# Decoder layer with product-key experts on one core: the lower weight parts of the last 24 blocks of the first expert stage made in two halves, TensorE waiting for each half

## The chip, the cores and the metric

The kernel runs on one core of a Trainium2 chip. The metric is the device time in microseconds (us) from the first to the last instruction, as the median of several runs. The engines are TensorE (PE; its weight loads PEld stand apart), VectorE (DVE), ScalarE (ACT), GpSimd (POOL) and SyncE (SP, which here only issues transfers).

## The reference, cut to what matters

The layer is an attention part followed by an expert part. The change lies in the expert part, for 256 tokens of 2048 values and 16384 experts, of which each token uses 8 x 16:

```python
def peer(h, w_query, sub_keys, expert_u, expert_v):
    q = (t @ w_query).reshape(n_tok, PEER_HEADS, 2, PEER_HALF)
    s = jnp.einsum('thcd,hcnd->thcn', q, sub_keys)
    v1, i1 = lax.top_k(s[:, :, 0], PEER_TOPK)
    v2, i2 = lax.top_k(s[:, :, 1], PEER_TOPK)
    ...
    gate = jax.nn.softmax(best, axis=-1)
    ...
        u_sel = expert_u[ec]
        a = jax.nn.gelu(jnp.einsum('cd,chkd->chk', tc, u_sel), approximate=False)
        w = (gc * a)
        return jnp.einsum('chk,chkd->cd', w, expert_v[ec])
```

## The kernel before, in words

The kernel does not gather all chosen experts. For 192 tokens (`TD`) it multiplies with every expert and zeroes the unchosen ones by the gate; for the other 64 tokens (`TS`) it gathers the chosen rows.

**Two parts of a weight.** Each float32 weight is used as the sum of a rounded upper part (`whi`, a copy made by ACT) and the rest, the lower part, which DVE makes as weight minus upper part. The inputs are split in the same way (`zhi`, `zlo`).

**First expert stage.** `B_U` = 128 blocks of 1 MB of `expert_u` come in one after the other into three slots (`load_block`, SP). For block b, ACT makes the upper part (`hi_block`, L435), DVE the lower part (`lo_block`, L441), and PE works in `expert_block`: 16 matmuls of 384 columns with the upper part (L749), then 16 of 192 columns with the lower part (L752). The lower part lies in one of two places, so its name in the profile is `wlo` for even blocks and `xr` for odd ones. PE waits for `hi_done` ahead of L749 and for `lo_done` ahead of L752; `lo_done` counts two for each block. SP waits for the same count before it loads a new block into the slot. Blocks 4 to 127 run in a loop on PE, while DVE's and ACT's work is written out block by block.

**DVE's other work in this stage.** In the pass of block n, DVE adds up the products of block n-1 (`expert_sum`, L1488), does up to two steps of other work (`step`) and only then makes the lower part of block n+1. The steps are the choice of the 16 best experts of each head (L1390 to L1427, which ends at about block 106) and `row_product` (L1434), the product of a gathered row of `expert_u` with the 64 tokens' inputs. Where these stand is set by a table:

```python
def row_at(n):
    if n < 46:
        return 6 + n * 22 // 5
    if n < ROWS:
        return 207 + (n - 46) * 27 // 10
```

A pass has two steps, so rows 46 to 63 are multiplied in blocks 103 to 126, one in every 1.35 blocks. `row_product` waits until its row has come in (`row_in`).

**POOL** works through one list (`gather`, L1097, and the scatter of gates, L1102) in the order of the same steps; it waits for DVE only where a row's buffer (three in a ring) is still in use. After its last scatter it waits for all of them and loads the first gates (L1137), which DVE multiplies in (`gate_weights`, L1478) and ACT and DVE split (`weight_hi`, L1036 and L1037; `weight_lo`, L1483) for the second stage.

**Second expert stage.** 128 blocks of `expert_v` run in the same way (`value_block`, L770), followed by the sum over gathered rows and the output.

Of the kernel before, what the change touches and what calls it, by code (L numbers as in the profile page):

```python
# [29 lines left out]
ALU = mybir.AluOpType  # L30
# [5 lines left out]
KC = D // P  # L36
# [20 lines left out]
B_BRANCH, B_OUT, B_QUERY, B_U, B_V = KC, KC, HEADS, NK, NK  # L57
# [106 lines left out]
def hybrid_layer(nc, stream, u_cols, u_rows, v_rows, x_t, params, consts, h1_rows, gates_at, out):  # L164
    with ExitStack() as ctx:
# [3 lines left out]
        def sem(name):  # L169
            return ctx.enter_context(nc.semaphore(name))  # L170
# [10 lines left out]
        def bank(b, a=0, w=512):  # L181
            return psum[:, b * 512 + a:b * 512 + a + w]
# [137 lines left out]
        lows = [wlo.rearrange("p (z n) -> p z n", z=2), z_sparse]  # L320
# [6 lines left out]
        u_blocks, v_blocks = (t.rearrange("(c p) n -> c p n", p=P) for t in (u_cols, v_rows))  # L327
        TURN = 15
        ROUTES = 2 * HEADS
        BEFORE = 12  # L330

        def route_at(t, m):
            n = t * 8 + m
            return n * 3 // 4 - BEFORE if t < 2 else 1 + (n - 16) * TURN // 8
# [6 lines that stand above are left out]
            return 2 * B_U + 8 + (n - ROWS) * (2 * B_V - 20) // ROWS  # L341

        def gather_at(n):
            return max(row_at(n) - 8, row_at(n - RING) + 1) if n >= RING else -BEFORE

# [6 lines left out]
        def row_loads(n):  # L352
            s = row_buffer(n)
            return 16 * (n // RING + 1 if n < ROWS else (ROWS + RING - 1 - s) // RING + (n - ROWS) // 2 + 1)

        ROUTE_STEPS = {m: [(t, k) for t in range(ROUTES) for k in range(8) if route_at(t, k) == m]
                       for m in range(-BEFORE, 2 * B_U)}
        GATE_STEPS = {route_at(t, 7) + 3: t for t in range(ROUTES)}
        ROW_STEPS = {row_at(n): n for n in range(2 * ROWS)}
# [9 lines left out]
        def f(ap):  # L369
            return ap.bitcast(F32)  # L370
# [4 lines left out]
        hi_done, lo_done, half_done = sem("hi_done"), sem("lo_done"), sem("half_multiplied")  # L375
# [61 lines left out]
        def lo_block(dve, b):  # L437
            dve.wait_ge(hi_done, 2 * F_U + 2 * b + 2)
            dve.wait_ge(half_done, 2 * F_U + 2 * b - 2)
            halves = [t.rearrange("p (z n) -> p z n", z=2) for t in (slots[b % 3], f(whi[:, b % 2 * D:(b % 2 + 1) * D]))]  # L440
            nc.vector.tensor_tensor(lows[b % 2], *halves, ALU.subtract).then_inc(lo_done, 2)  # L441

        @block.sync
        def _(sp):
# [79 lines left out]
        def _(pe):  # L524
# [72 lines left out]
            with pe.Fori(0, HEADS) as i:  # L597
# [8 lines left out]
                for p in range(PER_HEAD):  # L606
# [30 lines left out]
                    if p in (5, 6):  # L637
                        j, b = p - 5, (7, 5)[p - 5]
# [6 lines left out]
                    if p in (7, 8):  # L645
                        j, b = p - 7, (3, 4)[p - 7]
# [91 lines left out]
            def low(q, c):  # L738
                return lows[q % 2][:, c // 8, c % 8 * P:(c % 8 + 1) * P]

            def expert_block(base, b, q):
                hi_w, at = whi[:, q % 2 * D:(q % 2 + 1) * D], U_BANKS[q]
                if b in (2, 3):
                    pe.wait_ge(scores_sb, HEADS)
                else:
                    pe.wait_ge(bank_free, base + b + 1 - (2 if b > 3 else 0))
                pe.wait_ge(hi_done, base * 2 + 2 * b + 2)
                for c in range(KC):
                    mm(bank(at, 0, 2 * TD), hi_w[:, c * P:(c + 1) * P], z_all[:, :, c, 0:TD // TS, :], start=c == 0, stop=False)  # L749
                pe.wait_ge(lo_done, base * 2 + 2 * b + 2)  # L750
                for c in range(KC):
                    last = mm(bank(at, 0, TD), low(q, c), zhi[:, c, 0:TD // TS, :], start=False, stop=c == KC - 1)  # L752
                last.then_inc(half_done, 2)

            for b in range(4):
                expert_block(F_U, b, b)
                if b == 0:
                    head_scores(HEADS - 1)
            with pe.Fori(0, B_U // 4 - 1) as i:
                for q in range(4):  # L760
                    expert_block(i * 4 + F_U, 4 + q, q)
# [44 lines left out]
        def _(act):  # L806
# [220 lines left out]
            def route_helps(n):  # L1027
                for t in range(2, ROUTES):
                    if t > 2 and n == max(0, route_at(t, 0) // 2 - 2):
                        route_scores(t)  # L1030
                    if n == route_at(t, 5) // 2 + 1:
                        route_gates(t)
# [39 lines left out]
        def _(pool):  # L1072
# [47 lines left out]
            pool.wait_ge(rows_out, 16)  # L1120
            for m in range(-BEFORE, 2 * B_U):
                for n in range(ROWS):
# [21 lines left out]
        def _(dve):  # L1144
# [345 lines left out]
            for n in range(B_U):  # L1490
                if n:
                    expert_sum(n - 1)
                step(2 * n)
                step(2 * n + 1)
                if n < B_U - 1:
                    lo_block(dve, n + 1)
                if n == B_U - 2:
                    gate_weights(0)
            weight_lo(0)
            expert_sum(B_U - 1)  # L1500
            lo_block(dve, B_U)
            gate_weights(1)
            for c in range(B_V):
                n = B_U + c
                step(2 * n)
                if c < B_V - 2:
                    gate_weights(c + 2)
                step(2 * n + 1)
                if c < B_V - 1:
                    weight_lo(c + 1)  # L1510
                    lo_block(dve, n + 1)
                if c == B_V - 4:
                    dve.wait_ge(acc_moved, 16)
                    V.tensor_tensor(res[TS:P, :], res[TS:P, :], acc[TS:P, :], ALU.add).then_inc(sparse_out, 1)
# [84 lines left out]
```

## Time and profile before

| what | value |
|---|---|
| time, median of 3 runs | 2035.23 us (2028.74 to 2038.39) |
| profiled execution: its time, its span | 2037.99 us, 2036.2 us |
| PE, DVE, ACT, POOL busy, share of the span | 97%, 81%, 56%, 34% |
| granted clock of TensorE, mean over the span | 0.994 |
| first expert stage in the profiled execution | from about 830 to 1437.7 us |
| second expert stage | from 1437.7 us to the end |

The busy shares are means over stages with different limits, and a PE that is 97% busy is not a PE at its peak. What bounds a stage is read from what its engines wait for. The profiled execution is a run of its own, near the upper end of the three.

### The profile page before, as it was taken

The page shows a single profiled execution, that of the slowest core. Times are in us where ns is not written, and L with a number is a line of the kernel's source. Part 1 is how long each engine was busy: PE and PEld are TensorE (multiplying, and loading weights), DVE is VectorE, ACT ScalarE, POOL GpSimd, SP SyncE. Part 2 cuts the span into 40 slices and gives each one's busy share as a digit, 9 for nine tenths or more (in the row PEclk, how much of TensorE's full clock was granted, in tenths as well). Part 3 has the DMA queues.
Part 4 walks back from the last instruction along what each step waited for, and adds up shares of the span by engine and source line. Part 5 has one row for each costly group of instructions (what it writes and reads, how often), then busy time and mean ns, then how long its engine had stood idle before and what let it go on. Part 6 is the DMA issues. An engine that isn't in the chain of part 4 may idle for free. (4 is left out here: it accounts for less than half of the span.)

```text
span 2036.2 us, 32512 instructions
## 1 busy us (share of the span) xinstructions
PE 1978.6 (97%) x11640; PEld 1747.7 (86%) x11640; DVE 1657.6 (81%) x2323; ACT 1141.5 (56%) x1636; POOL 684.5 (34%) x352
## 2 busy tenths in 40 slices
PE   6999999999999999999999999998999999999998
PEld 4999889988988887999999999998777777777776
DVE  6765676567677657999999999987888888888896
ACT  5665566556577535556656565654555555555454
POOL 2000000000000000688888888888222222222220
PEclk9999999999999999999999999998999999999999
DMA  5555545555545554899999999999999999999997
GB/s 182 187 185 196 185 157 179 189 196 166 176 153 186 172 178 165 301 323 322 326 319 319 323 329 330 350 364 338 320 389 370 364 378 375 382 360 387 370 381 232
DMA packets 137568, 565.28 MB, mean 278 GB/s; under 512 B 44240, under 2 KB 52304, under 8 KB 88112
## 3 DMA queue, kind: packets, MB, share of 16 engines
q1 hardware_dynamic: 87456, 415.36, 56.7%
q0 software_dynamic: 49920, 147.33, 21.4%
q10 hardware_dynamic: 144, 2.10, 0.3%
q8 instruction: 12, 0.20, 0.0%
q14 instruction: 36, 0.29, 0.0%
HBM read 547.18 MB, written 16.88 MB: 277 GB/s over the span
## 5 line engine op out<-in xcount | busy, mean ns | idle before, releaser
L429 DVE TENSOR_TENSOR wlo<-raw,whi 128x1024 fp32r<-128x1024 f32 x242 | 293.8, 1223 | 162.3 <-PE psum L555 106.5
L749 PE MATMUL psum<-xr,whi 128*128 128x384 f32 x2048 | 383.6, 339 | 0.0
L551 PE MATMUL psum<-xr,whi 128*128 128x512 f32 x1408 | 365.0, 401 | 9.0 <-DVE xr L1302 5.4
L770 PE MATMUL psum<-whi,xr 128*128 128x512 f32 x1536 | 370.1, 390 | 2.3 <-DVE xr L1483 1.0
L749 PEld LDWEIGHTS psum<-xr,whi 128*128 128x128 f32 x2048 | 354.0, 190 | 0.2
L770 PEld LDWEIGHTS psum<-whi,xr 128*128 128x128 f32 x1536 | 288.0, 188 | 65.4 <-ACT whi L435 2.2
L435 ACT ACTIVATE whi<-raw 128x2048 fp32r<-128x2048 f32 x169 | 322.7, 1909 | 26.4 <-DMA raw<-v_rows 20.5
L551 PEld LDWEIGHTS psum<-xr,whi 128*128 128x128 f32 x1408 | 254.6, 190 | 59.5 <-issue 6.4
L1097 POOL DMA_INDIRECT arena<-v_rows,small x64 | 139.5, 2180 | 403.6 <-DVE arena L1448 402.9
L422 ACT ACTIVATE whi<-raw 128x1024 fp32r<-128x1024 f32 x244 | 248.9, 1053 | 36.3 <-PE psum L555 18.4
L1102 POOL DMA_INDIRECT gates<-small x96 | 214.3, 2233 | 29.3 <-issue 29.3
L1097 POOL DMA_INDIRECT arena<-u_rows,small x64 | 102.1, 1596 | 340.9 <-DMA small<-arena 320.1
L1102 POOL DMA_INDIRECT gates<-arena x96 | 205.3, 2139 | 29.3 <-issue 29.3
L441 DVE TENSOR_TENSOR wlo<-raw,whi 128x2048 fp32r<-128x2048 f32 x84 | 192.2, 2288 | 26.2 <-issue 21.5
L441 DVE TENSOR_TENSOR xr<-raw,whi 128x2048 fp32r<-128x2048 f32 x86 | 196.7, 2287 | 16.0 <-issue 15.3
L555 PEld LDWEIGHTS psum<-xr,wlo 128*128 128x128 f32 x1408 | 192.0, 191 | 16.5 <-DVE wlo L429 2.1
L555 PE MATMUL psum<-xr,wlo 128*128 128x256 f32 x1408 | 197.0, 283 | 0.0
L1036 ACT ACTIVATE xr<-arena 128x192 fp32r<-128x192 f32 x128 | 46.7, 365 | 253.5 <-PE psum L770 249.2
L1047 ACT ACTIVATE arena<-psum 128x192 f32<-128x192 f32 x128 | 42.4, 331 | 243.2 <-PE psum L752 243.1
L435 ACT ACTIVATE whi<-arena 128x2048 fp32r<-128x2048 f32 x85 | 162.4, 1910 | 12.0 <-DMA arena<-v_rows 9.5
L1086 POOL DMA_DIRECT2D gates<-arena x8 | 11.5, 1433 | 443.7 <-ACT arena L911 443.7
L1434 DVE CUSTOM_DVE_ANT_0 arena<-psum,arena 128x2048 f32<-128x2048 f32 x64 | 146.2, 2284 | 11.7 <-DMA arena<-u_rows,small 11.0
(242 smaller groups left out, 3101.3 us busy)
## 6 DMA issues: line engine op xcount, KB each, us to landing
raw<-stream SPq DMA_DIRECT2D x244, 512.0 KB, 3.3
raw<-v_rows SPq DMA_DIRECT2D x85, 1024.0 KB
raw<-u_cols SPq DMA_DIRECT2D x84, 1024.0 KB
arena<-v_rows SPq DMA_DIRECT2D x43, 1024.0 KB
arena<-u_cols SPq DMA_DIRECT2D x42, 1024.0 KB
gates<-arena POOLq DMA_DIRECT2D x8, 1536.0 KB, 9.5
small<-gates SPq DMA_DIRECT2D x62, 192.0 KB, 8.2
arena<-x_t SPq DMA_DIRECT2D x4, 544.0 KB, 6.6
```

Of the source, the lines that this page charges most:

```text
L422: nc.scalar.activation(whi[:, s * HALF:(s + 1) * HALF], raw[:, s * HALF:(s + 1) * HALF], ACT.Copy).then_inc(hi_done, 1)
L429: nc.vector.tensor_tensor(wlo[:, k % 2 * HALF:(k % 2 + 1) * HALF], raw[:, s * HALF:(s + 1) * HALF], f(whi[:, s * HALF:(s + 1) * HALF]), AL ...
L435: nc.scalar.activation(whi[:, b % 2 * D:(b % 2 + 1) * D], slots[b % 3], ACT.Copy).then_inc(hi_done, 2)
L441: nc.vector.tensor_tensor(lows[b % 2], *halves, ALU.subtract).then_inc(lo_done, 2)
L551: mm(bank(b), whi[:, s * HALF + c * P:s * HALF + (c + 1) * P], both[c], start=start and c == 0, stop=False)
L555: last = mm(bank(b, 0, T), wlo[:, s * HALF + c * P:s * HALF + (c + 1) * P], hi[c], start=False, stop=stop and c == 7)
L749: mm(bank(at, 0, 2 * TD), hi_w[:, c * P:(c + 1) * P], z_all[:, :, c, 0:TD // TS, :], start=c == 0, stop=False)
L770: last = mm(at[:, (b * 4 + j * 2 + n) * 512:(b * 4 + j * 2 + n + 1) * 512], weights, src, start=begin, stop=end, skip_group_check=True)
L1036: A(Whi[q], one_weight(chunk), ACT.Copy)
L1097: pool.indirect_dma_start(got[s], None, table, bass.IndirectOffsetOnAxis(sparse_row[:, h:h + 1].bitcast(U32), 0)).then_inc(row_in[s], 16)
L1102: pool.indirect_dma_start(every, bass.IndirectOffsetOnAxis(at.bitcast(U32), 0), gate, None, compute_op=ALU.add).then_inc(scattered[b], 16)
L1434: V.tensor_tensor_reduce(out=got[s], in0=x_rows, in1=got[s], scale=1.0, scalar=0.0, op0=ALU.mult, op1=ALU.add, accum_out=dots[:, n:n + 1]) ...
```

## The change

`lo_block` makes the lower part of blocks 104 to 127 by two instructions of 1024 columns in place of one of 2048; each adds one to `lo_done`. In `expert_block`, PE now waits for the first count of the block ahead of the first eight lower matmuls, and for the second ahead of the other eight. This wait is in the code of all 128 blocks; where a block's lower part is still made at once, both counts come with the one instruction. The waits of ACT and SP are as they were.

```diff
@@ -327,6 +327,7 @@
         ROUTES = 2 * HEADS
+        LO_SPLIT = B_U - 24
         BEFORE = 12
@@ -438,7 +439,11 @@
             halves = [t.rearrange("p (z n) -> p z n", z=2) for t in (slots[b % 3], f(whi[:, b % 2 * D:(b % 2 + 1) * D]))]
-            nc.vector.tensor_tensor(lows[b % 2], *halves, ALU.subtract).then_inc(lo_done, 2)
+            if LO_SPLIT <= b < B_U:
+                for z in range(2):
+                    nc.vector.tensor_tensor(lows[b % 2][:, z], *(t[:, z] for t in halves), ALU.subtract).then_inc(lo_done, 1)
+            else:
+                nc.vector.tensor_tensor(lows[b % 2], *halves, ALU.subtract).then_inc(lo_done, 2)
@@ -747,8 +752,10 @@
-                pe.wait_ge(lo_done, base * 2 + 2 * b + 2)
+                pe.wait_ge(lo_done, base * 2 + 2 * b + 1)
                 for c in range(KC):
+                    if c == KC // 2:
+                        pe.wait_ge(lo_done, base * 2 + 2 * b + 2)
                     last = mm(bank(at, 0, TD), low(q, c), zhi[:, c, 0:TD // TS, :], start=False, stop=c == KC - 1)
```

On DVE, this is the place around blocks 122 and 123 before the change (ISA is the row product, which the profile calls CUSTOM_DVE_ANT_0):

```order
L1434 ISA arena,small<-psum,arena 128x2048 [waits expert_rows_in1]
L1434 ISA small 128x1
L441 TENSOR_TENSOR wlo<-arena,whi 128x2048 [waits half_multiplied,hi_done]
L1488 TENSOR_TENSOR arena<-psum,arena 128x192 [waits x_lo_products,half_multiplied]
L1434 ISA arena,small<-psum,arena 128x2048 [waits expert_rows_in2]
```

And the same place of the changed kernel, where seven lines more in the file shift the line numbers:

```order
L1441 ISA arena,small<-psum,arena 128x2048 [waits expert_rows_in1]
L1441 ISA small 128x1
L444 TENSOR_TENSOR wlo<-arena,whi 128x1024 [waits half_multiplied,hi_done]
L444 TENSOR_TENSOR wlo<-arena,whi 128x1024
L1495 TENSOR_TENSOR arena<-psum,arena 128x192 [waits x_lo_products,half_multiplied]
L1441 ISA arena,small<-psum,arena 128x2048 [waits expert_rows_in2]
```

The lower part still stands behind the row product, and only the one instruction has become two.

On PE, this is one block in the loop before the change, the even kind:

```order
L747 REGISTER_ALU [waits bank_free]
L749 MATMUL psum<-xr,whi 128x384 [waits hi_done]
L749 MATMUL psum<-xr,whi 128x384 x15
L752 MATMUL psum<-xr,wlo 128x192 [waits lo_done]
L752 MATMUL psum<-xr,wlo 128x192 x15
L746 REGISTER_ALU
```

And one block in the loop of the changed kernel:

```order
L752 REGISTER_ALU [waits bank_free]
L754 MATMUL psum<-xr,whi 128x384 [waits hi_done]
L754 MATMUL psum<-xr,whi 128x384 x15
L755 REGISTER_ALU
L759 MATMUL psum<-xr,wlo 128x192 [waits lo_done]
L759 MATMUL psum<-xr,wlo 128x192 x7
L759 MATMUL psum<-xr,wlo 128x192 [waits lo_done]
L759 MATMUL psum<-xr,wlo 128x192 x7
L751 REGISTER_ALU
```

The second half of the lower matmuls has a wait of its own, and a register instruction that works out its count has come in ahead of the first.

## Rows read from the trace of the kernel before

**Rows 1.** Waits of PE in the first expert stage: total us, times, longest us.

```profile
PE psum L752 <- DVE wlo L441: 9.1, 9, 3.6
PE psum L752 <- DVE xr L441: 3.2, 5, 1.5
```

**Rows 2.** Timeline of PE, blocks 104 to 127: start, us, instruction, idle before.

```profile
1318.15 2.03 PE L752 MATMUL psum<-xr,wlo 128*128 128x192 f32 x16 [0.41 <-DVE wlo L441]
...
1324.48 2.03 PE L752 MATMUL psum<-xr 128*128 128x192 f32 x16 [1.49 <-DVE xr L441]
...
1330.92 2.97 PE L749 MATMUL psum<-xr,whi 128*128 128x384 f32 x16
1333.73 1.92 PE L752 MATMUL psum<-xr 128*128 128x192 f32 x16
1335.49 2.97 PE L749 MATMUL psum<-xr,whi 128*128 128x384 f32 x16
...
1377.11 2.05 PE L752 MATMUL psum<-xr,wlo 128*128 128x192 f32 x16 [2.06 <-DVE wlo L441]
1378.98 4.54 PE L749 MATMUL psum<-xr,whi 128*128 128x384 f32 x16
...
1409.94 3.73 PE L752 MATMUL psum<-xr,wlo 128*128 128x192 f32 x16 [3.56 <-DVE wlo L441]
1413.46 4.38 PE L749 MATMUL psum<-xr,whi 128*128 128x384 f32 x16
...
1435.98 1.93 PE L752 MATMUL psum<-xr 128*128 128x192 f32 x16
1437.74 0.65 PE L770 MATMUL psum<-whi,xr 128*128 128x512 f32 x2
```

**Rows 3.** Timeline of DVE ahead of the waits of blocks 104, 105, 116 and 122.

```profile
1315.81 2.29 DVE L441 TENSOR_TENSOR wlo<-arena,whi 128x2048 fp32r<-128x2048 f32 x1
...
1322.14 2.28 DVE L441 TENSOR_TENSOR xr<-raw,whi 128x2048 fp32r<-128x2048 f32 x1
...
1372.55 2.29 DVE L1434 CUSTOM_DVE_ANT_0 arena<-psum,arena 128x2048 f32<-128x2048 f32 x1 [3.95 <-DMA arena<-u_rows,small]
...
1405.38 2.29 DVE L1434 CUSTOM_DVE_ANT_0 arena<-psum,arena 128x2048 f32<-128x2048 f32 x1 [5.55 <-DMA arena<-u_rows,small]
1407.59 0.08 DVE L1434 DVE_READ_ACCUMULATOR2_ANT small<- 128x1 f32 x1
1407.59 2.29 DVE L441 TENSOR_TENSOR wlo<-arena,whi 128x2048 fp32r<-128x2048 f32 x1
1409.80 0.35 DVE L1488 TENSOR_TENSOR arena<-psum,arena 128x192 f32<-128x192 f32 x1
```

**Rows 4.** Waits of POOL in the first expert stage, as in rows 1.

```profile
POOL gates L1102 <- issue: 58.5, 192, 0.3
...
POOL arena L1097 <- DVE small L1434: 2.8, 4, 1.9
```

**Rows 5.** Groups of DVE instructions by form: line, form, count, busy us, mean ns.

```profile
L429 DVE TENSOR_TENSOR wlo<-raw,whi 128x1024 fp32r<-128x1024 f32 x242 | 293.8, 1223 | 162.3 <-PE psum L555 106.5 <-PE psum L541 52.5 <-DVE small L1415 1.0
...
L441 DVE TENSOR_TENSOR wlo<-raw,whi 128x2048 fp32r<-128x2048 f32 x84 | 192.2, 2288 | 26.2 <-issue 21.5 <-ACT whi L435 4.0
```

**Rows 6.** Busy us by stretch: PE, PEld, DVE, ACT, POOL; granted clock, DMA share, GB/s.

```profile
1300.00:1325.00 25.00, 23.09 (x159) 22.46 (x159) 24.52 (x37) 15.24 (x19) 20.38 (x10) 1.00 0.99 366
1325.00:1350.00 25.00, 25.00 (x179) 25.00 (x179) 23.61 (x22) 12.51 (x17) 21.95 (x11) 1.00 1.00 369
...
1409.90:1413.40 3.50, 3.46 (x16) 3.47 (x17) 3.50 (x4) 0.00 (x0) 2.94 (x2) 0.50 1.04 377
```

**Rows 7.** Timeline of ACT at the end of the first expert stage.

```profile
1435.91 0.24 ACT L1037 ACTIVATE xr<-arena 128x64 fp32r<-128x64 f32 x1
```

**Rows 8.** Busy us in a stretch of the second expert stage, columns as in rows 6.

```profile
1500.00:1600.00 100.00, 100.00 (x440) 77.57 (x439) 86.89 (x79) 51.51 (x66) 27.55 (x12) 1.00 0.98 368
```

**Rows 9.** Largest wait of PE's weight loads in the second expert stage.

```profile
PEld psum L770 <- ACT whi L435: 2.2, 3, 0.9
```

## The prediction

> **What bounds the kernel now.** I read first what PE waits for in the first expert stage, because the change can only give back waits for the lower part. The chain of waits is short: PE waits 12.3 us for lower parts in 608 us [rows 1], of 2036. Then PE's timeline shows where. From block 104 on, it is idle ahead of L752 four times: 0.41, 1.49, 2.06 and 3.56 us, together 7.5 us. Between these it runs without a gap, one block in 4.57 us (1330.92 to 1335.49) [rows 2]. Counting back from the last L752 at 1435.98, one block per row, the four are blocks 104, 105, 116 and 122. So 20 of the 24 blocks have no wait to give back; these can only lose.
>
> Next, what made DVE late there. In blocks 104 and 105 it was DVE itself: it was busy for 24.52 of 25 us [rows 6]. In 116 and 122 it was not: DVE stood 3.95 and 5.55 us in front of the row product, until a gathered row had landed, and the lower part was queued behind that product [rows 3]. The rows come from POOL, whose gaps are nearly all its own 0.3 us between two instructions (192 times ahead of scatters); for DVE it waited 2.8 us in the whole stage [rows 4]. So late rows come by POOL's clock, hardly by PE's or DVE's. The transfers are loaded to 0.99 and 1.00 meanwhile [rows 6].
>
> Last, who takes over a gain. The second expert stage has PE busy for 100 of 100 us [rows 8], and the largest group of waits of its weight loads is 2.2 us [rows 9]: a time won at its start is mostly kept to the end.
>
> **The change, part by part.**
>
> *One late block.* Take block 122, and count from the start of its lower part, 1407.59 [rows 3]. Before, the instruction ends at 2.29 and PE starts 0.06 later, at 2.35 (1409.94). The 16 matmuls hold PE until the next upper part starts, 1.87 us later at the full clock (block 116: 1377.11 to 1378.98) [rows 2]. That is 4.22 us in all. After, the first half ends at 1.22 (the mean of L429, the same operation on 1024 columns [rows 5]) and PE starts at 1.28. Its eight matmuls take half of 1.87, 0.94 us, so it stands at the second wait at 2.22. The trace has no two such halves in a row, but L1488 starts 2.21 us behind the start of an L441 whose record is 2.29 long [rows 3]: the next instruction starts 0.08 us before the record ends. So the second half ends at 1.14 + 1.22 = 2.36, PE goes on at 2.42 and is done at 3.36. The block gains 4.22 - 3.36 = 0.86 us. If the halves do not overlap, the second ends at 2.44 and the gain is 0.78; if PE had no second wait, it would be 1.07. I take 0.86, since the overlap is seen on the same instruction.
>
> *Block 104* gains its 0.41 us: the second half is done at about 1318.2, and PE, which came at 1317.74, needs it at 1318.7. *Blocks 105 and 116* gain 0.86 each.
>
> *Where the gains go.* The sum of the four would be 0.41 + 3 x 0.86 = 3.0 us. But a PE that comes 1.27 us earlier out of block 105 meets the row of block 116 at the same time as before, and waits 1.27 us longer for it: what it wins there is given back, and only the 0.86 us by which it starts earlier on that block's lower part remain. The same happens again at block 122. So what is left at the end is the gain of the last late block, 0.86 us, not the sum. The idle times ahead of 116 and 122 come to 2.06 + 1.27 - 1.07 = 2.3 us and 3.56 + 0.86 - 1.07 = 3.4 us, about what they were.
>
> *The clock.* Behind the two long waits PE runs at the lower of its two levels: granted 0.50 at 1409.9 to 1413.4 [rows 6], that is 1.2 in place of 2.4 GHz. Three parts are longer for it: 4.54 and 4.38 for 2.97, and 3.73 for 2.03 [rows 2], together 1.57 + 1.41 + 1.70 = 4.7 us. As the idle times ahead stay what they were, I count none of it as won. Behind the 1.49 us wait of block 105 there is no such slowdown, so if block 116 waited only about that long, 1.57 us could come back.
>
> *Cost on DVE.* 24 instructions become 48. A pair costs 2 x 1.223 - 2.288 = 0.158 us more by the records [rows 5], or 0.08 less with the overlap: 24 x 0.08 = 1.9 us, at most 3.8. It is hidden by DVE's own slack: from 1325 to 1350 it is busy for 23.61 of 25 us [rows 6], which leaves 1.39 us in 5.5 blocks, or 0.25 per block. In blocks 104 and 105 there is no slack, and they cost up to 0.3 us, which the wait at 116 swallows. SP's loads leave as much later, at most 0.16 us, with three slots in front of it.
>
> The Trainium skill speaks against such a split: "VectorE: DVE Perf Modes", section on the TRN2 errata, says that a large tile pays a fixed latency once and small tiles pay it for each, and gives some 150 cycles, an estimate of 0.156 us at its 0.96 GHz. By that rule alone the change would cost 24 x 0.156 = 3.7 us of DVE. The difference of the two means agrees in size; that the whole of it falls on the path is the rival DVE below.
>
> *Cost on PE.* A wait and half a register instruction more in each block, 128 times, with nothing to give back in 104 of them. The nearest row is the existing wait for `lo_done` when it is already met. L749's 16 matmuls have starts (2.97 - 0.34) / 15 = 0.175 us apart (0.34 us being the modelled length of the last), so the last starts 2.63 behind the first; L752 starts 2.81 behind it [rows 2], again 0.18 us later. A met wait costs between 0 and 0.01 us, 128 of them 0 to 1.3 us. I take 0.
>
> *Sum.* 0.86 - 0 - 0 = 0.9 us less. Against the profiled execution that is 2037.99 - 0.9 = 2037.1; that execution lies 2.8 us above the median, from which the forecast is made: 2035.23 - 0.9 = **2034.3 us**. The three runs of before lie 9.7 us apart, so 0.5% (10.2 us) is about what a measurement can tell from no change.
>
> **Rivals.**
>
> *Waits add up.* Rows might follow DVE's pace after all (POOL did wait for it four times), and then all four gains stay: 3.0 us, or 4.6 with the slowdown behind block 116 gone. But the second stage cannot start before its first weight is split: ACT's L1037 ended at 1436.15 and PE came at 1437.74 [rows 7, 2]. This comes from POOL's last scatters, so a lead beyond 1.6 us is lost again, unless these come earlier too: 2033.6, at the most 2030.6.
>
> *All of it.* If rows came in time by chance and both slowdowns went, 7.5 + 4.7 = 12.2 us would be gone: 2023. The change does not touch POOL's list, so there is little for it.
>
> *DVE bound.* All 24 pairs cost 0.16 us on the path: +3.8 - 0.9 = +2.9, so 2038. It needs a DVE without slack over all 24 blocks; rows 6 show that only as far as 1325.
>
> *PE held by its second wait* (the other side). The place is the middle of L759 in all 128 blocks. At 0.01 us it is +1.3 - 0.9 = +0.4 (2035.6). It decides from 0.08 us per block (10.2 us), eight times what the existing wait costs; then 2045. Against it is that two waits per block already pass without a gap.
>
> *Nothing done* is excluded as far as the order goes: 24 pairs and the waits are there. But the rows may land so that no block is late, and then the gain is 0.
>
> **Chances and range.** Last late block alone, or less: 0.62. Waits add up: 0.20. All of it: 0.04. DVE bound: 0.09. PE held: 0.05, of which most over 10.2 us. With the scatter of the runs, whose median of three may lie some 3 us off on either side: faster by over 0.5% 0.06, same 0.89, slower 0.05. The range goes from 2027.5 (the largest sum of waits that add up, 2030.6, less 3) to 2040 (DVE bound, 2038, plus 2).
>
> **What would show it.** Right: L444 comes 48 times at about 1.22 us, its pairs starting about 1.14 apart; L759 shows in late blocks a first wait that is shorter by about 1.07 for the same lateness of the row, and a second one of about 0.2 us; blocks that wait for nothing still take 4.57 us; the two halves never hold L1495 or the next row product back for long. Late rows again precede the longest waits, and PE's lead at 1437 is about 1 us. Wrong: a block of 4.65 us or more without a wait (PE held); waits of PE in blocks between 106 and 115 that had none (DVE bound); or rows that land earlier relative to the end of the stage, by which the whole sum of waits, not the last one, would be gone.

## The result and the profile after

The changed kernel takes 2023.86 us (2022.94 to 2026.39, 4 runs), beside 2035.15 us before (2028.74 to 2038.39) on the same chip: a ratio of 0.9942, 95% interval 0.9924 to 0.9959. It is 11.3 us faster; forecast were 0.9, and a range that ended at 2027.5. On another chip, in a later set of runs, the changed kernel took 2028.55 us beside 2034.82, a ratio of 0.9963 (0.9950 to 0.9976). So the two medians gain 11.3 and 6.3 us, and the intervals go from about 5 to 15 us. On each chip the profiled execution of the changed kernel was the fastest of its set.

From the page of the changed kernel:

```profile
span 2021.1 us, 32660 instructions
...
PE 1972.0 (98%) x11640; PEld 1742.5 (86%) x11640; DVE 1658.1 (82%) x2347; ACT 1141.1 (56%) x1636; POOL 665.7 (33%) x352
```

The span is 15.1 us shorter. 1.0 us of it is gone before the first expert stage, whose first matmul starts at 825.87 in place of 826.89, and 2.6 us lie in the second, which took 586.3 us in place of 588.9 from its first matmul to its last. In the profiles of the runs below that length lies between 586 and 591 us, without relation to the gain. The rest, 11.4 us, is the first expert stage, all of it from block 104 on (11.6 us; up to there it took 0.2 us more). This is PE's timeline there:

```profile
1313.94 2.97 PE L754 MATMUL psum<-xr,whi 128*128 128x384 f32 x16
1316.75 1.92 PE L759 MATMUL psum<-xr,wlo 128*128 128x192 f32 x16
1318.51 2.98 PE L754 MATMUL psum<-xr,whi 128*128 128x384 f32 x16
1322.57 2.27 PE L759 MATMUL psum<-xr 128*128 128x192 f32 x16 [1.08 <-DVE xr L444]
1324.68 2.96 PE L754 MATMUL psum<-xr,whi 128*128 128x384 f32 x16
...
1370.40 2.97 PE L754 MATMUL psum<-xr,whi 128*128 128x384 f32 x16
1373.21 1.92 PE L759 MATMUL psum<-xr,wlo 128*128 128x192 f32 x16
1374.97 2.97 PE L754 MATMUL psum<-xr,whi 128*128 128x384 f32 x16
...
1400.65 1.92 PE L759 MATMUL psum<-xr,wlo 128*128 128x192 f32 x16
...
1425.28 0.64 PE L777 MATMUL psum<-whi,xr 128*128 128x512 f32 x2
```

Block 104 waits no longer. Block 105 waits 1.08 us and a little in its middle (its 16 matmuls are recorded with 2.27 us in place of 2.03). Blocks 116 (1373.21) and 122 (1400.65), which waited 2.06 and 3.56 us [rows 2], do not wait at all, and the three slow parts at them are gone: L754 takes 2.97 us, and the granted clock, the first of the last three figures here, is 1.00 in these stretches, where it was 0.50 from 1409.9 to 1413.4 [rows 6]:

```profile
1350.00:1400.00 50.00, 50.00 (x352) 50.00 (x352) 46.25 (x50) 28.00 (x34) 41.36 (x26) 1.00 1.06 402
1400.00:1425.00 25.00, 25.00 (x179) 25.00 (x178) 21.33 (x25) 13.18 (x19) 9.36 (x8) 1.00 0.99 373
```

From the first matmul of block 104 to the second stage it is 111.3 us (1313.94 to 1425.28); before, it was 123.0 (1314.76 to 1437.74). At 4.57 us each, 24 blocks need 109.7.

So at blocks 116 and 122 PE did not gain by starting on a first half; the lower parts there were no longer late. DVE has no wait for a gathered row any more, in the whole stage. Its longest group of waits there before was this (total us, times, longest us):

```profile
DVE arena L1434 <- DMA arena<-u_rows,small: 11.0, 4, 5.5
```

The longest of the changed kernel are these:

```profile
DVE arena L1495 <- ACT arena L1054: 4.6, 7, 1.8
DVE xr L444 <- ACT whi L436: 2.3, 3, 0.9
```

The rows came in time because POOL issued them earlier. This is the gather of the row that block 116 waited for, before (its product could start at 1372.55 only [rows 3]) and of the changed kernel (product at 1367.36, without a wait):

```profile
1364.80 0.99 POOL L1097 DMA_INDIRECT arena<-u_rows,small  x1 [0.30 <-issue]
```

```profile
1352.54 1.19 POOL L1104 DMA_INDIRECT arena<-u_rows,small  x1 [0.31 <-issue]
```

POOL's groups of instructions between 1313 and 1420 us (count | busy us, mean ns of one | idle before), before:

```profile
L1102 POOL DMA_INDIRECT gates<-small x31 | 73.1, 2357 | 9.5 <-issue 9.5
L1097 POOL DMA_INDIRECT arena<-u_rows,small x15 | 22.1, 1473 | 4.6 <-issue 4.3 <-DVE small L1434 0.3
```

And of the changed kernel:

```profile
L1109 POOL DMA_INDIRECT gates<-small x33 | 55.9, 1695 | 10.1 <-issue 10.1
L1104 POOL DMA_INDIRECT arena<-u_rows,small x15 | 24.0, 1601 | 6.9 <-DVE small L1441 3.5 <-issue 3.4
```

A scatter takes 1.695 us in the mean in place of 2.357; a gather takes a little more, 1.601 in place of 1.473. The last scatter starts at 1405.38, before at 1422.28. What made scatters longer shows in the timeline, when DVE's and POOL's rows are laid side by side. Before the change:

```profile
1345.54 2.28 DVE L1434 CUSTOM_DVE_ANT_0 arena<-psum,arena 128x2048 f32<-128x2048 f32 x1
1346.52 1.00 POOL L1097 DMA_INDIRECT arena<-u_rows,small  x1 [0.30 <-issue]
...
1347.75 2.29 DVE L441 TENSOR_TENSOR xr<-raw,whi 128x2048 fp32r<-128x2048 f32 x1
1347.83 3.65 POOL L1102 DMA_INDIRECT gates<-small  x1 [0.30 <-issue]
...
1407.43 1.56 POOL L1102 DMA_INDIRECT gates<-small  x1 [0.30 <-issue]
```

After it:

```profile
1314.96 2.36 DVE L444 TENSOR_TENSOR wlo<-arena,whi 128x1024 fp32r<-128x1024 f32 x2
1315.43 2.16 POOL L1109 DMA_INDIRECT gates<-small  x1 [0.30 <-issue]
1317.23 0.35 DVE L1495 TENSOR_TENSOR arena<-psum,arena 128x192 f32<-128x192 f32 x1
...
1321.29 2.35 DVE L444 TENSOR_TENSOR xr<-raw,whi 128x1024 fp32r<-128x1024 f32 x2
```

The gather at 1346.52 lies inside a row product and takes 1.00 us. The scatter at 1347.83 begins just behind the start of a lower part and ends at 1351.48, 1.44 us after that lower part ended (1350.04). In the changed kernel the scatter at 1315.43 ends at 1317.59, 1.41 us after the end of the *first* half (1314.96 + 1.22 = 1316.18). A scatter that meets no such instruction takes 1.54 to 1.57 us in this stretch. So does one that starts first: that of 1407.43 starts 0.16 us ahead of the lower part of block 122 (1407.59 [rows 3]) and takes 1.56.

### The profile page after: what moved, and what is told of

The parts are those of the page before. It is cut to its first block and busy times, and to the rows that moved or that the text cites. A ratio compares the mean times of both kernels' runs of the same rounds, so it can differ in the third digit from the quotient of the medians.

```text
span 2021.1 us, 32660 instructions
## 1 busy us (share of the span) xinstructions
PE 1972.0 (98%) x11640; PEld 1742.5 (86%) x11640; DVE 1658.1 (82%) x2347; ACT 1141.1 (56%) x1636; POOL 665.7 (33%) x352
## 5 line engine op out<-in xcount | busy, mean ns | idle before, releaser
L754 PE MATMUL psum<-xr,whi 128*128 128x384 f32 x2048 | 380.7, 337 | 0.0
L754 PEld LDWEIGHTS psum<-xr,whi 128*128 128x128 f32 x2048 | 351.0, 188 | 0.2
L1109 POOL DMA_INDIRECT gates<-small x96 | 192.4, 2004 | 29.3 <-issue 29.3
L446 DVE TENSOR_TENSOR wlo<-raw,whi 128x2048 fp32r<-128x2048 f32 x76 | 173.9, 2288 | 23.2 <-issue 19.5
L446 DVE TENSOR_TENSOR xr<-raw,whi 128x2048 fp32r<-128x2048 f32 x78 | 178.4, 2287 | 17.6 <-issue 16.7
L1455 DVE SCALAR_TENSOR_TENSOR arena<-arena,small 128x2048 f32<-128x2048 f32 x64 | 150.1, 2346 | 0.0
```

The lines of the kernel that those rows point to most:

```text
L1109: pool.indirect_dma_start(every, bass.IndirectOffsetOnAxis(at.bitcast(U32), 0), gate, None, compute_op=ALU.add).then_inc(scattered[b], 16)
L1455: V.scalar_tensor_tensor(acc, got[s], dots[:, k:k + 1], acc, ALU.mult, ALU.add).then_inc(row_used, 1)
```

## Theories and experiments

**Theory A.** An indirect transfer of POOL (a gather or a scatter) that starts while DVE runs an instruction with both inputs in SBUF, the on-chip memory, is held until that instruction ends. Each lower part could hold it for nearly its 2.29 us; halves let it in after 1.22. So POOL's list runs faster, rows land in time, and the waits and the slowdowns behind them go. **Theory B**, the one for which the change was made: PE starts each late block on its first half. A third possibility is that the shifted instructions or another rhythm of DVE did it.

The Trainium skill has a rule behind theory A: "SBUF — State Buffer", section "Who interferes with whom", says that a DVE instruction with two SBUF inputs contends with a GpSimd instruction that reads SBUF. The same page of the Trainium skill, in "Summary: rules for kernel authors", adds that the second one to issue is blocked until the first has finished. The rows above agree where DVE comes first: a scatter ends 1.4 us after the lower part that it met, and the row product, with one input in PSUM (the memory that TensorE writes to), holds nothing. Where POOL comes first they show no such wait: 104 of the 127 lower parts that L441 made in this stage started while a gather or a scatter was running, and the longest of these took 2.294 us, beside a mean of 2.29.

In the runs below, ratios are to the kernel before, on the same chip. The length of the last 24 blocks is that from the first upper matmul of block 104 to the second stage, in the profiled execution (before 123.0, changed 111.3).

### 1. DVE's halves alone

```diff
-                pe.wait_ge(lo_done, base * 2 + 2 * b + 1)
+                pe.wait_ge(lo_done, base * 2 + 2 * b + 2)
                 for c in range(KC):
-                    if c == KC // 2:
-                        pe.wait_ge(lo_done, base * 2 + 2 * b + 2)
```

> DVE makes the lower parts of blocks 104 to 127 in halves as in the changed kernel, but PE waits for both halves at once as before. Theory A (opening for POOL: an indirect transfer of POOL is held while DVE runs an instruction with both inputs in SBUF, and halves let it in earlier, so that rows land earlier): the whole gain stays but for the one wait at block 105, so 10 to 11.5 us faster than before; scatters and gathers of the last 24 blocks take about 1.6 us each as after the change, not 2.1; no wait of PE at blocks 116 and 122. Theory B (early start of PE on the first half): the gain is gone, within 1 us of before.

2026.14 us, ratio 0.9947 (0.9929 to 0.9965), 9.5 us; last 24 blocks 112.1 us; scatters 1.705 us. The gain is there without PE's new waits, but for 0.8 us in the last 24 blocks. Theory B falls.

### 2. PE's waits alone

```diff
-            if LO_SPLIT <= b < B_U:
-                ...
-            else:
-                nc.vector.tensor_tensor(lows[b % 2], *halves, ALU.subtract).then_inc(lo_done, 2)
+            nc.vector.tensor_tensor(lows[b % 2], *halves, ALU.subtract).then_inc(lo_done, 2)
```

> Only PE's code has the two waits; DVE makes each lower part by one instruction. Theory A: as before, within 2 us, with POOL's instructions about 2.1 us each from 1350 to 1400 and waits of PE at late rows again. Theory B says the same, since nothing starts earlier; a theory that the gain comes from the shifted instructions of PE says about 11 us faster.

2035.78 us, ratio 0.9999 (0.9985 to 1.0012); scatters 2.328 us, and DVE again waits for rows:

```profile
DVE arena L1436 <- DMA arena<-u_rows,small: 11.5, 5, 3.7
```

The waits of PE, and the code that they shift, cost nothing and bring nothing that these runs can show (the interval is 3 us to either side).

### 3. Two pieces, the first nearly whole

```diff
-                for z in range(2):
-                    nc.vector.tensor_tensor(lows[b % 2][:, z], *(t[:, z] for t in halves), ALU.subtract).then_inc(lo_done, 1)
+                for n in (slice(0, 960), slice(960, 1024)):
+                    nc.vector.tensor_tensor(lows[b % 2][:, :, n], *(t[:, :, n] for t in halves), ALU.subtract).then_inc(lo_done, 1)
```

PE waits for both, as in 1.

> 24 pairs again and one wait of PE, but the two pieces have 1920 and 128 columns, so that the first holds DVE for 2.15 of 2.29 us. Theory A: POOL is held nearly as long as before and gets the opening only behind 2.1 us; most of the gain is lost, 0 to 4 us faster than before. A theory that it is the additional DVE instruction or the longer pair (another timing of DVE against the rest) says about 11 us faster, as with halves.

2033.23 us, ratio 0.9986 (0.9973 to 0.9999). POOL's groups in the same stretch as above:

```profile
L1107 POOL DMA_INDIRECT gates<-small x33 | 72.9, 2208 | 10.0 <-issue 9.7 <-DVE small L1439 0.3
L1102 POOL DMA_INDIRECT arena<-u_rows,small x15 | 23.5, 1568 | 4.6 <-issue 4.6
```

As many DVE instructions as in 1, and the gain is 2.4 us, not 9.5: scatters are still 2.208 us long, and one row is late by 4.85 us. It is not the number of instructions; it is how long one holds POOL.

### 4. The same length, one input in PSUM

```diff
-                for z in range(2):
-                    ...
+                rows = x_rows.rearrange("p (z n) -> p z n", z=2)
+                nc.vector.tensor_tensor(lows[b % 2], halves[0], rows, ALU.subtract).then_inc(lo_done, 2)
```

> The lower parts of blocks 104 to 127 are made by one instruction of 2048 columns as before, but its second input is the 2048 columns of token rows that lie in PSUM, in place of the upper part; so these 24 lower parts hold other values, and the length of the instruction is the same. Theory A: with one input in SBUF, POOL is not held at all; its instructions take 1.0 and 1.55 us, rows land earlier than after the change, 9 to 12 us faster than before. If the length of DVE's instruction alone mattered, or only the halves, no gain: within 2 us of before.

This kernel leaves out the subtraction of the upper part in 24 blocks, so it shows times only: 2026.74 us, ratio 0.9950 (0.9932 to 0.9969), 8.9 us; last 24 blocks 112.0 us. POOL's groups and two rows of its timeline with DVE's:

```profile
L1107 POOL DMA_INDIRECT gates<-small x33 | 53.4, 1617 | 10.1 <-issue 10.1
L1102 POOL DMA_INDIRECT arena<-u_rows,small x15 | 14.9, 994 | 19.2 <-DVE small L1439 17.4 <-issue 1.8
```

```profile
1354.27 2.29 DVE L444 TENSOR_TENSOR wlo<-raw,psum 128x2048 fp32r<-128x2048 f32 x1
1354.88 0.99 POOL L1102 DMA_INDIRECT arena<-u_rows,small  x1 [0.30 <-issue]
```

DVE's instruction is 2.29 us long, as before the change, and writes the same place. POOL runs in the middle of it for its bare 0.99 us. The scatters' mean of 1.617 holds one of 3.63 us that started at 1312.34, under the last lower part made the old way; the other 32 and all gathers lie at 1.57 us or below. So what holds POOL is the second input in SBUF, not the length and not the output. This settles theory A. POOL is even freer than with halves, and waits 17.4 us for buffers instead; the time is that of 1, because no row is late in either.

### 5 and 6. The last 12 and the first 12 of the 24 blocks

```diff
-        LO_SPLIT = B_U - 24
+        LO_SPLIT = B_U - 12
```

> As the changed kernel, but only the last 12 blocks (116 to 127) in halves. Theory A (POOL held by DVE): POOL falls behind from block 105 on as before the change, so the row of block 116 is still late, with an idle time of PE of 1 to 2 us there; from there POOL catches up, and the wait of 3.6 us at block 122 goes. 5 to 9 us faster than before. If a late row were a matter of the last blocks alone, the whole gain, 11 us.

```diff
-            if LO_SPLIT <= b < B_U:
+            if LO_SPLIT <= b < B_U - 12:
```

> The complement of the run with the last 12: only blocks 104 to 115 in halves, blocks 116 to 127 by one instruction each. Theory A (POOL held by DVE, its lag building up from block 105 on): POOL is not behind at block 116, so the first late rows go; its lag builds up again in the last 12 blocks, over half the length. 6 to 11 us faster than before, more than the 3 us of the last 12 blocks alone. If what counts were only which lower parts near the waits at 116 and 122 are cut, the last 12 would have won more than the first 12.

The last 12: 2031.00 us, ratio 0.9979 (0.9969 to 0.9990), 3.0 us and not the 5 to 9 expected. The first 12, on another chip: 2027.69 us, ratio 0.9960 (0.9945 to 0.9974), 7.1 us. The waits of DVE for rows, first of the last 12, then of the first 12:

```profile
DVE arena L1441 <- DMA arena<-u_rows,small: 8.3, 4, 4.1
```

```profile
DVE arena L1441 <- DMA arena<-u_rows,small: 4.3, 1, 4.3
```

The order is as theory A has it: POOL's lag builds up from block 105 on, and preventing it in the first 12 blocks is worth more than shortening it afterwards. Before the change, the time from the end of a row's gather to its product fell from 16.7 us (gather of 1309.91) to 6.8 (that of 1364.80). How much more the first 12 are worth is not shown: the ratios come from two chips and their intervals overlap, and in the profiled executions the last 24 blocks take 116.9 and 115.9 us, only 1.0 us apart. That halves would let POOL catch up once it is behind was wrong: four rows were still late.

### 7. All blocks in halves

```diff
-        LO_SPLIT = B_U - 24
+        LO_SPLIT = 1
```

> As the changed kernel, but blocks 1 to 127 in halves. Theory A: POOL's instructions are shorter in the whole stage, but rows were not late before block 104, so nothing is won there; DVE, which sets the pace up to block 105, pays 0.06 to 0.08 us more for each of some 100 blocks. 3 to 8 us slower than the changed kernel, 3 to 8 us faster than before. If shorter holds of POOL were worth something everywhere, or PE's earlier start were, faster than the changed kernel.

2031.12 us, ratio 0.9988 (0.9977 to 0.9999), 2.9 us. Two rows of its timeline of PE, the starts of blocks 0 and 104:

```profile
823.81 3.05 PE L754 MATMUL psum<-xr,whi 128*128 128x384 f32 x16
...
1317.48 1.76 PE L754 MATMUL psum<-xr,whi 128*128 128x384 f32 x9
```

Up to block 104 it takes 493.7 us; the changed kernel took 488.1 (825.87 to 1313.94). The 5.6 us are 0.05 for each of 103 pairs, the price of a pair where DVE sets the pace (it is busy for 457.4 of the 465 us from 840 to 1305). The ten other profiles with undivided lower parts and the same table up to there lie between 487.9 and 490.5 us, so the price is 0.03 to 0.06. POOL's busy time in that stretch falls from 404.6 (changed kernel) to 333.7 us and wins nothing, since no row is late there. From block 104 on it gains like the changed kernel (112.9 us).

### 8. Quarters

```diff
-                for z in range(2):
-                    ...
+                for z in range(2):
+                    for n in (slice(0, 512), slice(512, 1024)):
+                        last = nc.vector.tensor_tensor(lows[b % 2][:, z, n], *(t[:, z, n] for t in halves), ALU.subtract)
+                    last.then_inc(lo_done, 1)
```

PE waits for all of them, as in 1.

> The last 24 blocks in four pieces of 512 columns, PE waiting for all of them. Theory A: POOL's indirect instructions take 1.4 to 1.6 us (between the halves' 1.64 and the 1.38 without any hold), but with halves no row is late any more, so the time is that of the run with halves and one wait of PE, or up to 2 us more for DVE's pieces: 8 to 10 us faster than before. If each piece less were worth as much again as the first, some 15 us faster than before.

2025.67 us, ratio 0.9958 (0.9943 to 0.9973); last 24 blocks 112.4 us. Nothing more than with halves. A gather takes 1.177 us in place of 1.6, but a scatter 1.775. The timeline shows why:

```profile
1353.91 2.49 DVE L445 TENSOR_TENSOR wlo<-raw,whi 128x512 fp32r<-128x512 f32 x4
1354.27 1.20 POOL L1104 DMA_INDIRECT arena<-u_rows,small  x1 [0.66 <-DVE small L1441]
1355.77 2.07 POOL L1109 DMA_INDIRECT gates<-small  x1 [0.30 <-issue]
```

The gather is let in after the first quarter, so the scatter behind it still meets the fourth, and ends 1.44 us after that (1356.40). Eight scatters of the 33 last 2.07 us in this way.

### 9. Two rows moved into the last blocks

```diff
-            if n < 46:
-                return 6 + n * 22 // 5
+            if n < 44:
+                return 6 + n * 23 // 5
             if n < ROWS:
-                return 207 + (n - 46) * 27 // 10
+                return 207 + (n - 44) * 24 // 10
```

> The changed kernel with two row products moved out of the blocks in which DVE sets the pace: rows 0 to 43 every 4.6 steps in place of 4.4, and rows 44 to 63 every 2.4 steps from 207 on in place of 2.7. If DVE has room again in the last blocks now that rows are not late, the two products (2.2 us each) and their blocks come cheaper: 2 to 5 us faster than the changed kernel. If POOL or DVE becomes late again in the last blocks, slower than the changed kernel.

2026.46 us, ratio 0.9965 (0.9952 to 0.9979): no better than the changed kernel. Up to block 104 it is 1.8 us faster (486.3 against 488.1), but the last 24 blocks take 115.6 us in place of 111.3, with rows late again (5 waits, 4.2 us) and 2.0 us of waits of PE for the upper part. The 2 to 5 us that were expected did not come: the last blocks had no room for two rows more.

### 10. The changed kernel beside halves with one wait, on one chip

> The changed kernel itself, on the same chip as the next run. Against it: what PE's two waits add to DVE's halves. The early start is worth 0.86 us at each block that still waits by the prediction's own sum; one such block (105) is left, so 0.5 to 1.5 us faster than the next run. If the early start were a good part of the gain, 4 us or more.

> DVE's halves with one wait of PE for both, on the same chip as the changed kernel: 0.5 to 1.5 us slower than that, some 10 us faster than before.

2028.55 us (2023.39 to 2031.18) for the changed kernel and 2026.36 us (2024.61 to 2027.76) with one wait; ratios 0.9963 (0.9950 to 0.9976) and 0.9954 (0.9940 to 0.9967). Expected were 0.5 to 1.5 us in favour of the early start; the medians lie 2.2 us the other way, within their scatter. The early start brings nothing that these runs can show. In the profiled executions it is 0.8 us over the last 24 blocks (111.3 against 112.1, the same as in the first profiles of these two kernels), about what one late block was counted at.

## Why the prediction was wrong

**The step that failed** is the one under "What bounds the kernel now": "So late rows come by POOL's clock, hardly by PE's or DVE's", and what hung on it, "The change does not touch POOL's list, so there is little for it", in the rival *All of it*. POOL's list is not touched, but its pace is, and DVE's instructions set it. By the groups above, 31 x (2.357 - 1.54) + 15 x (1.473 - 0.99) = 32.6 us of POOL's 95.2 us between 1313 and 1420 were over the bare lengths (0.99 us for a gather, 1.54 for a scatter), and each of the 22 instructions that were longer began under a lower part. The reading of [rows 4] was right as far as it went. It shows what POOL waits for *ahead of* an instruction. The hold lies *inside* the instruction and counts as busy. It could have been read off the same trace: scatters of one kind took from 1.54 to 3.67 us, and the long ones between 1313 and 1420 us all began under an L441. These are their minimum, median and maximum before and after:

```profile
L1102 POOL DMA_INDIRECT gates<-small x96: 1540/1988/3668, 830.0 to 1422.3; - x96
```

```profile
L1109 POOL DMA_INDIRECT gates<-small x96: 1540/1565/3653, 829.0 to 1405.4; - x96
```

*All of it* came about (12.2 us there, 2023), but not by a chance landing of rows, for which it had 0.04: its number came out, and its mechanism was missing from the prediction. The prediction's own last sign of being wrong is what happened: rows landed earlier, and the whole sum of waits went.

**Point by point.** *One late block*: the second half starts 1.14 us behind the first (two of them take 2.36 in all), as taken. At block 105, the one block left that waits, PE starts 1.28 us behind the start of the lower part (1321.29 to 1322.57) and is done at 3.39 (1324.68), where 1.28 and 3.36 were worked out. The early start is real; its 0.86 us for one block is what the times of run 10 cannot tell from nothing. *Where the gains go*: with rows at POOL's pace the gains would be swallowed at 116 and 122, which no run shows, because the rows moved. *The clock*: the 4.7 us, none of which was counted as won, came back with the waits. *Cost on DVE*: forecast 0.08 us per pair and hidden. L1495 starts 2.27 us behind the start of a pair (1314.96 to 1317.23), where L1488 came 2.21 behind one instruction [rows 3]: 0.06 us. Run 7 has 0.05 us where DVE sets the pace, and in the last blocks none is seen. So *DVE bound* did not come about. The Trainium skill's rule on a fixed latency of each instruction ("VectorE: DVE Perf Modes", on the TRN2 errata) priced the split at an estimated 3.7 us; by run 7's 0.05, 24 pairs are 1.3 us even without cover, and the measurement decides. *Cost on PE*: 0, as taken (blocks of 4.57 us as before, and run 2 within its 3 us). *Who takes over a gain*: the second stage began 1.60 us after its first weight was split (L1044 ended at 1423.68), as before (1.59): that limit moved along, because the last scatters came 17 us earlier, the "unless" of the rival *Waits add up*.

What stays open is where the two chips' gains of 11.3 and 6.3 us part. On both, the last 24 blocks of the profiled execution take 111.3 us; the slower executions of the second chip (up to 2031.18 us, where the profiled one took 2023.39) have no profile.

## What to carry to other kernels

When an engine "waits for nothing" but its instructions of one kind differ in length by a factor of two, lay them beside the other engines' instructions in time: here a hold inside an instruction was counted as busy. In this kernel, long DVE instructions with both inputs in SBUF delayed gathers and scatters that POOL issued; cutting them, or taking one input from PSUM, let POOL in. It was worth something only where a gathered row was late, and cost about 0.05 us for each cut where DVE set the pace.

## What the runs showed of the hardware

In the kernel before and the changed one, between 826 and 1440 us, a held scatter ends 1.41 to 1.44 us after the DVE instruction that held it, and a held gather 0.85 to 0.88 us, whether that instruction has 2048 or 1024 columns. Two DVE inputs in SBUF hold it; one in SBUF and one in PSUM do not, at the same length of 2.29 us and the same output (run 4). No wait of DVE of that length for POOL is seen: a lower part of 2048 columns that starts while a gather or a scatter is running takes its usual 2.27 to 2.30 us; the largest delay is one first half of the changed kernel, at 1391.06 beside a scatter at 1391.10, with 1.30 us in place of 1.22. Without a hold, a gather takes about 0.99 us and a scatter 1.54 to 1.60.
